# Leaving out the ten filler matmuls between the output projection and the first expert

## The chip, the cores and the metric

The kernel runs on one core of a Trainium2 chip. The metric is the device time of one execution in microseconds (us); of the kernel before there are three runs, and their median counts.

## The reference, cut to what matters

One layer of a streaming encoder is computed in float32 for 512 prompt rows and 64 sample rows of 1024 features. The second half of the layer is a mixture of 32 experts; a router picks one of four groups and two of its eight experts for each row.

```python
def trunk_layer(x, ...):
    h = rmsnorm(x, g1)
    proj = jnp.einsum('bld,dp->blp', h, w_in)
    ...
    mix = jnp.einsum('blm,md->bld', jnp.concatenate([a_out, p_out, s_out], axis=-1), w_out)
    x = x + mix
    x = x + hier_moe(rmsnorm(x, g2), rc_w, rc_b, rf_w, rf_b, w_gate, w_up, w_down)

def hier_moe(x, ...):
    lc = jnp.dot(t, rc_w) + rc_b                    # 4 group logits
    lf = (jnp.dot(t, rf_w) + rf_b)                  # 32 expert logits
    ...                                             # arg max of the group, top 2 in it, softmax: gates
    for g in range(N_GROUPS):
        hg = jnp.einsum('td,edf->tef', t, w_gate[e])
        hu = jnp.einsum('td,edf->tef', t, w_up[e])
        h = jax.nn.silu(hg) * hu * gates[:, g, :, None]
        y = y + jnp.einsum('tef,efd->td', h, w_down[e])
```

## The kernel before, in words

All engines are programmed by hand with semaphores; each engine runs its own instructions strictly in the order written. The stages are: the input projection with the three mixers, the output projection (`output`, L1410), the router logits (`transpose_hn2` L1422 and `logits` L1436), the routing, and then one `turn` for each of the 32 experts.

**The routing** (roughly 207 to 224 us) is a conversation between VectorE and TensorE. VectorE works out which experts each row takes (`Mb`, `memb`). TensorE counts the rows ahead of each one with six short bf16 matmuls (L1464, L1467; semaphore `pos_ps`). VectorE turns the counts into one-hot tables (`onehot_s`). TensorE multiplies these with `onehot_v`, giving the row numbers for each expert (ten matmuls of `rows_of_places`, L1477; `idx_ps`), and later with `onehot_g`, giving the gates (ten more of L1477). VectorE writes `idx`, goes straight on with the gates (`take_gates`) and with rows past 64 of an expert (`blocks_past_first`), and only then copies the first expert's rows out of PSUM (`work(main, 0)`, L1173). GpSimd gathers the rows of expert n by `idx` into `xg` (L595). `transpose_x` (four transposes, L1491) turns them round for the first expert.

**One turn** on TensorE: `gate_up` (32 instructions, L1501; the semaphore `half_ps` after the first 16, `gu_ps` at the end), the home-coming products of the pair before (`send_home`, L1532, from turn 2 on), two transposes (L1512), the transposes of the next expert's rows (L1491), and `down` (16 instructions, L1521; `dn_ps`).

**The weights** of an expert are six loads of 1 MB, 6 MB in all. There are three slots in SBUF. The SyncE queue loads the first three experts ahead; the last two loads of that, `wd` of expert 2 (L498), wait for the first gather (`xg_in[0]`). From expert 3 on, the loads of a slot are issued as TensorE frees it, three times a turn:

```python
sp.wait_ge(main["half_ps"], done)
load_gate_up(n, s, halves=(0,))      # two loads, L492
sp.wait_ge(main["gu_ps"], done)
load_gate_up(n, s, halves=(1,))      # two loads, L492
sp.wait_ge(main["dn_ps"], done)
load_down(n, s)                      # two loads, L498
```

**The fillers** are matmuls of 128 by 512 on the first row tile of `x_sb` into PSUM bank 4, whose result nobody reads. They are issued by `stay_warm(count, x)` (L1275) and take no wait of their own. The tuple `WARM` holds their counts at four places: 3 before the six bf16 matmuls, 2 before the row numbers, 4 before the gates, 1 between the first `transpose_x` and turn 0. Each of the ten is two matmul instructions in the trace. Another tuple, `WARM_START`, does the same at the very start of the kernel and is not touched.

Of the kernel before, what the change touches and what calls it, by code (L numbers as in the profile page):

```python
# [116 lines left out]
def build(nc, x_prompt, x_sample, state_conv, state_pool, norm1_g, w_in, conv_w, pool_w, pool_scale,  # L117
# [250 lines left out]
    ON_ACT = "puc"  # L368

    WARM_START = (3, 1)  # L370
    WARM = (3, 2, 4, 1)

    def evacuated(eng, n):

# [44 lines left out]
    with nc.Block() as block:  # L419
# [848 lines left out]
        def _(pe):  # L1268
            mm = nc.tensor.matmul

            def stay_warm(count, x):


                for _ in range(count):
                    mm(ps[:, 4, :], x[:, 0:P], x[:, 0:512], start=True, stop=True)  # L1275
# [183 lines left out]

            stay_warm(WARM[0], x_sb[:, 0, :])  # L1460
            pe.wait_ge(memb_ready, 1)
# [9 lines left out]
            def rows_of_places(bank, at, width, columns):  # L1471

                for i in range(2 * NT):
                    if bank == 6 and at == 0 and i % NT == 0:
                        pe.wait_ge(onehot_ready, i // NT + 1)
                    n = TOK[i // 2]
                    last = mm(ps[:, bank, at:at + width], onehot_s[0:n, i, :, :].rearrange("p h b -> p (h b)"),  # L1477
                              columns[0:n, i], start=(i == 0), stop=(i == 2 * NT - 1))
                last.then_inc(idx_ps, 1)

            stay_warm(WARM[1], x_sb[:, 0, :])
            pe.wait_ge(rows_ready, 1)
            rows_of_places(6, 0, NE, onehot_v)
            stay_warm(WARM[2], x_sb[:, 0, :])
            pe.wait_ge(gates_ready, 1)
            rows_of_places(6, NE, 2 * NE, onehot_g)

            def transpose_x(S, s, landed, need):
                pe.wait_ge(landed, need)
                for c in range(KD // 2):  # L1490
                    last = nc.tensor.transpose(ps[:, 0, c * P:(c + 1) * P], xg[:, s, c * P:(c + 1) * P], ident)  # L1491
                last.then_inc(S["xT_ps"], 1)
# [81 lines left out]
            transpose_x(main, 0, xg_in[0], 16)  # L1574
            stay_warm(WARM[3], x_sb[:, 0, :])
            for n in range(LAST):
# [55 lines left out]
```

## Time and profile before

| | us |
|---|---|
| median of three runs | 704.45 (703.61 to 705.2) |
| the profiled execution | 703.53 |
| its span, first to last instruction | 701.7 |
| TensorE busy in the span | 661.7 (94%) |
| mean DMA rate over the span | 328 GB/s |

The trace is of one execution; times in it count from the first instruction. PE is TensorE's matmuls, PEld its weight loads, DVE VectorE, ACT ScalarE, POOL GpSimd, SP SyncE; a name with q is the engine's sequencer. "Idle before" is time in which an engine stood still, with what ended it. PEclk is the granted TensorE clock as a share of 2.4 GHz: 1.00 is 2.4, 0.50 is 1.2. The DMA share is the mean busy share of the 16 DMA engines; values a little over 1 come from overlapping packets.

### The profile page before, as it was taken

To read this page: it belongs to the slowest core of one execution; us is meant where nothing else is said; L and a number is where in the kernel's file an instruction comes from. 1 tells how busy PE (TensorE), PEld (TensorE's weight loads), DVE (VectorE), ACT (ScalarE), POOL (GpSimd) and SP (SyncE) were. 2 spreads that over 40 slices of the span, in tenths; PEclk is the share of its full clock that TensorE was granted. 3 is DMA by queue.
4 is the path that set the end of the run, shared out by engine and by line. 5 is a ranking of instruction groups with operands and counts; after the bars stand their busy time and mean duration, and the time that the engine had idled before them with its cause. 6 is when DMAs were issued, how large, how long until landed. Compare 5 with 4: busy or idle time off the path is not lost.

```text
span 701.7 us, 8819 instructions
## 1 busy us (share of the span) xinstructions
PE 661.7 (94%) x3762; PEld 370.3 (53%) x3762; DVE 300.9 (43%) x536; ACT 111.1 (16%) x203; POOL 45.7 (7%) x48
## 2 busy tenths in 40 slices
PE   7999999999988999999999999999999999999982
PEld 4999999887864343443434434434344333334331
DVE  4646238612438243344435433443243433324337
ACT  6421253301320001000000000010000010000005
POOL 2000000000002010001000100010000100000001
PEclk9999999999989999999999999999999999999997
DMA  9940600088148999999999999999999999999953
GB/s 287 336 144 3 240 1 1 1 345 328 78 187 336 412 420 418 421 420 419 417 418 420 420 419 419 420 420 417 419 420 419 418 420 418 420 421 420 418 207 135
DMA packets 45515, 229.82 MB, mean 328 GB/s; under 512 B 7876, under 2 KB 15061, under 8 KB 21155
## 3 DMA queue, kind: packets, MB, share of 16 engines
q1 hardware_dynamic: 42915, 224.52, 79.4%
q0 software_dynamic: 2560, 4.73, 1.9%
q8 instruction: 30, 0.49, 0.3%
q14 instruction: 10, 0.08, 0.0%
HBM read 228.03 MB, written 4.85 MB: 332 GB/s over the span
## 4 chain that ended last, share of the span: by engine, by line
PE 60%; DMA 17%; SPq 15%; DVE 5%; issue 1%; ACT 1%; POOLq 0%; DVEq 0%
PE ps L1501 17%; DMA w<-in_moe_w_up 16%; PE ps L1339 13%; SPq L492 10%; PE ps L1521 9%; PE ps L1410 8%; PE ps L1532 5%; SPq L498 5%; PE ps L1436 1%; PE ps L1512 1%; DVE hexT L1181 1%; DVE x_sb L831 1%; PE ps L1303 1%; PE ps L1305 1%; PE ps L1304 1%
## 5 line engine op out<-in xcount | busy, mean ns | idle before, releaser
L1501 PE MATMUL ps<-w,xT 128*64 128x512 f32 x1024 | 227.9, 593 | 12.0 <-DMA w<-in_moe_w_up 12.0
L1501 PEld LDWEIGHTS ps<-w,xT 128*64 128x64 f32 x1024 | 72.4, 137 | 161.7 <-issue 138.5
L831 DVE TENSOR_TENSOR x_sb<-ps,x_sb 128x512 f32<-128x512 f32 (+1 forms) x170 | 109.0, 682 | 45.4 <-PE ps L1410 32.7
L1521 PE MATMUL ps<-wd,hexT 128*64 128x512 f32 x512 | 116.9, 598 | 3.0 <-DVE hexT L1181 0.5
L831 DVE TENSOR_TENSOR hexp<-silu_g,ps 128x256 f32<-128x256 f32 x32 | 13.5, 421 | 194.3 <-ACT silu_g L789 194.3
L1521 PEld LDWEIGHTS ps<-wd,hexT 128*64 128x64 f32 x512 | 33.9, 136 | 65.4 <-issue 54.8
L1532 PE MATMUL ps<-y_hi,home 64*128 64x512 f32 (+1 forms) x320 | 66.4, 409 | 1.6 <-DVE y_lo L837 1.6
L1532 PE MATMUL ps<-y_lo,home 64*128 64x512 f32 (+1 forms) x320 | 63.2, 389 | 0.0
L595 POOL DMA_INDIRECT xg<-hn_rows,idx x32 | 36.0, 1124 | 371.8 <-PE ps L1491 353.6
L793 ACT ACTIVATE y_hi<-ps,gate_of 128x512 fp32r<-128x512 f32 x32 | 22.0, 688 | 211.5 <-PE ps L1521 211.5
L1339 PE MATMUL ps<-hT_hi,wi_hi 128*128 128x288 f32 x224 | 48.7, 299 | 0.0
L837 DVE SCALAR_TENSOR_TENSOR y_lo<-ps,gate_of,y_hi 128x512 fp32r<-128x512 f32 x32 | 24.0, 751 | 57.3 <-ACT y_hi L793 57.3
L789 ACT ACTIVATE silu_g<-ps 128x256 f32<-128x256 f32 x32 | 12.3, 385 | 226.4 <-PE ps L1501 226.4
L1339 PE MATMUL ps<-hT_lo,wi_hi 128*128 128x288 f32 x224 | 47.9, 296 | 0.0
L1532 PEld LDWEIGHTS ps<-y_hi,home 64*128 64x128 f32 (+1 forms) x320 | 28.5, 173 | 32.9 <-issue 24.3
L1339 PEld LDWEIGHTS ps<-hT_hi,wi_hi 128*128 128x128 f32 x224 | 36.2, 189 | 0.5
L1339 PEld LDWEIGHTS ps<-hT_lo,wi_hi 128*128 128x128 f32 x224 | 36.1, 189 | 0.0
L1410 PE MATMUL ps<-wo_hi,mix_hi 128*128 128x512 f32 (+1 forms) x80 | 31.5, 394 | 1.1 <-issue 1.1
L1532 PEld LDWEIGHTS ps<-y_lo,home 64*128 64x128 f32 (+1 forms) x320 | 28.7, 174 | 6.8
L1410 PE MATMUL ps<-wo_lo,mix_hi 128*128 128x512 f32 (+1 forms) x80 | 31.2, 390 | 0.0
L1410 PE MATMUL ps<-wo_hi,mixT_lo 128*128 128x512 f32 (+1 forms) x80 | 31.2, 390 | 0.0
L1173 DVE COPY xT<-ps 128x512 f32<-128x512 f32 x32 | 21.7, 678 | 0.1
(205 smaller groups left out, 575.1 us busy)
## 6 DMA issues: line engine op xcount, KB each, us to landing
wd<-in_moe_w_down SPq DMA_DIRECT2D x64, 1024.0 KB, 25.9
w<-in_moe_w_gate SPq DMA_DIRECT2D x63, 1024.0 KB, 25.7
w<-in_moe_w_up SPq DMA_DIRECT2D x63, 1024.0 KB, 26.8
wo<-in_w_out SPq DMA_DIRECT2D x2, 2048.0 KB, 10.8
x_sb<-in_x_prompt SPq DMA_DIRECT2D x4, 512.0 KB, 9.0
hn_rows<-hn2p SPq DMA_DIRECT2D x4, 512.0 KB, 2.7
out<-x_sb SPq DMA_DIRECT2D x4, 512.0 KB, 2.7
wi_v<-in_w_in SPq DMA_DIRECT2D x4, 384.0 KB, 8.1
```

The lines of the kernel that those rows point to most:

```text
L492: sp.dma_start(w1[s][:, a:a + 1, k, :].rearrange("p a k f -> p a (k f)"), (gate_v, up_v)[a][:, bass.ds(e, 1), k.start * F:k.stop * F]).the ...
L498: sp.dma_start(wd[s][:, 2 * half:2 * half + 2, :].rearrange("p (o c) d -> p o (c d)", o=1), down_v[:, bass.ds(e, 1), half, :]).then_inc(la ...
L595: nc.gpsimd.indirect_dma_start(out=out, out_offset=None, in_=hn2_rows, in_offset=bass.IndirectOffsetOnAxis(ap=at, axis=0), bounds_check=2 ...
L793: nc.scalar.activation(y_hi[buf][:], ps[:, 3, :], ACT.Copy, scale=gate).then_inc(S["hi_ready"], 1)
L831: return nc.vector.tensor_tensor(out, a, b, op)
L837: return nc.vector.scalar_tensor_tensor(out, a, s, b, op0, op1)
L1173: nc.vector.tensor_copy(out[:].rearrange("p c s -> p (c s)"), ps[:, 0, :]).then_inc(S["xT_ready"], 1)
L1339: last = mm(ps[:, pair(n) + bank, 0:b - a], w, h[:, k, a:b], start=(k + part == 0), stop=(k == KD - 1 and part == 2))
L1410: last = mm(ps[0:n, turn % 4, :], m[:, k, t], w[:, half, k, :], start=(i + part == 0), stop=(i == KD - 1 and part == 2))
L1501: last = mm(ps[64 * h:64 * h + 64, 1, :], lhs, w1[s][:, :, k, h * (F // 2):(h + 1) * (F // 2)], start=(k == 0), stop=(k == KD - 1))
L1521: last = mm(ps[64 * h:64 * h + 64, 3, :], lhs, wd[s][:, c, h * 512:(h + 1) * 512], start=(c == 0), stop=(c == F // P - 1))
L1532: last = mm(ps[0:n, banks[h], :], home[buf][r, t], y[buf][r, :], start=(i == 0), stop=(i == len(steps) - 1))
```

## The change

```diff
     WARM_START = (3, 1)
-    WARM = (3, 2, 4, 1)
+    WARM = (0, 0, 0, 0)
```

All four calls `stay_warm(WARM[i], x_sb[:, 0, :])` issue nothing, so twenty matmul instructions and their weight loads go. No wait, no semaphore and no other instruction changes.

## Rows read from the trace of the kernel before

**Rows 1.** The page: chain that ended last by engine, and DMA over 40 slices.
```profile
DMA  9940600088148999999999999999999999999953
...
PE 60%; DMA 17%; SPq 15%; DVE 5%; issue 1%; ACT 1%; POOLq 0%; DVEq 0%
```

**Rows 2.** Stretches: busy of each engine, granted clock, DMA share, GB/s.
```profile
219.00:224.50 5.50, 4.66 (x25) 2.63 (x25) 5.16 (x16) 0.00 (x0) 3.12 (x3) 1.00 0.60 166
224.50:227.00 2.50, 2.50 (x16) 0.79 (x14) 2.43 (x7) 0.00 (x0) 0.00 (x0) 1.00 0.97 410
...
620.00:670.00 50.00, 46.63 (x248) 18.83 (x244) 19.34 (x35) 3.91 (x7) 1.26 (x1) 1.00 1.01 419
```

**Rows 3.** SyncE's queue in order of time: start, us, load issued.
```profile
221.94 0.80 SPq L498 DMA_DIRECT2D wd<-in_moe_w_down  x2
227.20 0.33 SPq L492 DMA_DIRECT2D w<-in_moe_w_gate  x1
230.63 0.33 SPq L492 DMA_DIRECT2D w<-in_moe_w_gate  x1
```

**Rows 4.** The two `wd` loads of 221.94: issue to landing.
```profile
DMA to landing us min/median/max: 5.8/7.0/8.2
```

**Rows 5.** Clock around the routing: stretches as in Rows 2.
```profile
202.50:203.00 0.50, 0.50 (x5) 0.50 (x4) 0.00 (x0) 0.50 (x1) 0.00 (x0) 0.50 0.86 188
...
209.00:209.50 0.50, 0.50 (x2) 0.09 (x2) 0.40 (x3) 0.00 (x0) 0.00 (x0) 0.68 0.89 377
```

**Rows 6.** Timeline of 201 to 224 us: start, us, engine, line, operation [idle before].
```profile
201.28 0.70 PE L1422 MATMUL ps<-cst,hn2p 64*128 64x64 f32 x8 [1.98 <-DVE hn2p L837]
201.91 4.98 PE L1436 MATMUL ps<-rw,hn2T 128*128 128x36 f32 x32
206.82 4.07 PE L1275 MATMUL ps<-x_sb 128*128 128x512 f32 x6
212.28 0.26 PE L1464 MATMUL ps<-Mb,tri_b 128*128 128x192 bf16 x1 [1.39 <-DVE Mb L831]
212.37 0.48 PE L1467 MATMUL ps<-Mb,ones_b 128*128 128x160 bf16 x5
214.90 1.47 PE L1477 MATMUL ps<-onehot_v,onehot_s 128*128 128x32 f32 x10
217.54 1.21 POOL L595 DMA_INDIRECT xg<-hn_rows,idx  x1 [3.98 <-DVE idx L834]
219.44 1.71 PE L1477 MATMUL ps<-onehot_g,onehot_s 128*128 128x64 f32 x10
221.97 0.66 PE L1491 MATMUL ps<-cst,xg 128*128 128x128 f32 x4 [0.81 <-DMA xg<-hn_rows,idx]
222.76 0.69 DVE L1173 COPY xT<-ps 128x512 f32<-128x512 f32 x1
223.50 7.09 PE L1501 MATMUL ps<-w,xT 128*64 128x512 f32 x32
```

**Rows 7.** Timeline: the first fillers' weight loads, one for each two instructions.
```profile
207.83 0.34 PEld L1275 LDWEIGHTS ps<-x_sb 128*128 128x128 f32 x1 [0.52 <-issue]
208.69 0.34 PEld L1275 LDWEIGHTS ps<-x_sb 128*128 128x128 f32 x1 [0.52 <-issue]
```

**Rows 8.** Chain of waits: router logits at 2.4 GHz, at 1.2, first `onehot_s`: start, us.
```profile
180.47 1.71 PE ps L1436 x16
...
201.98 4.92 PE ps L1436 x32
...
213.93 0.83 DVE onehot_s L831
```

**Rows 9.** Timeline: eight transposes at 1.2 GHz, then eight at 2.4.
```profile
8.46 1.94 PE L1288 MATMUL ps<-cst,hstage 128*128 128x128 f32 x8 [2.71 <-DVE hstage L837]
...
190.12 1.07 PE L1422 MATMUL ps<-cst,hn2p 128*128 128x128 f32 x8
```

**Rows 10.** The second gather alone (issued 219.05): issue to landing.
```profile
DMA to landing us min/median/max: 3.3/3.3/3.3
```

## The prediction

> **What bounds the kernel now.** I read the chain of waits first [rows 1]: TensorE holds 60% of it, and DMA with SyncE's queue 32%. That is an average over stages, so the stretches come next [rows 2]. From 224.5 us on the DMA engines are full, at 410 to 420 GB/s; the 40 slices (17.5 us each) show it full in every one between 228 and 667 us [rows 1]. An expert is 6.29 MB, so DMA needs 15.0 us for one at 419 GB/s. TensorE is almost as busy, but after about 416 us it is TensorE that waits for weights. So the expert part is one unbroken stream of loads, and what sets the end is when this stream starts and how often it breaks. Just ahead of it is a hole: from 219.0 to 224.5 us DMA moves only 166 GB/s [rows 2], because the three slots are full or reserved. It ends with the `wd` loads at 221.94 (released by the first gather), then the loads at 227.20 (released by the first half of turn 0's `gate_up`) and at 230.63 (released by its end) [rows 3]. Whatever delays 227.20 moves the whole stream, and nothing after it has slack to give back.
>
> Then the clock [rows 5, 6]. TensorE stands still for 1.98 us before 201.28 and then does short router work. The clock is at 1.2 GHz from 202.5 us and returns to 2.4 at about 209.3 (0.68 is the mean of the half microsecond in which it rises), 2.5 us after the first fillers began at 206.82. From there to the experts it stays at 2.4.
>
> **The change, step by step.** What goes are twenty matmul instructions of at most 0.43 us each. Since TensorE works in order, a filler could only cost time where the next real operation was ready earlier. VectorE had the first half of `onehot_s` at 213.93 + 0.83 = 214.76 [rows 8] and the row numbers began at 214.90 [rows 6]: 0.14 us. At the gates I take the same, 0.15, and ahead of turn 0 0.05 (the copy of `xT` ends at 222.76 + 0.69 = 223.45, turn 0 starts at 223.50). These are the only direct gains; the first two enter the sum below, the third is too small to.
>
> What is added is a low clock. Without the fillers TensorE has no work from the end of the logits at 206.8 to 212.28, then 0.57 us (212.28 to 212.85), 1.47 and 1.71 us of small matmuls with holes between them, and four transposes [rows 6]. A stretch of 1.98 us idle and short work took the clock down before; I see nothing that would bring it up here. So the routing's matmuls run at 1.2 GHz. Their price: a row of the same sort, the logits, takes 1.71/16 = 0.107 us each at 2.4 and 4.92/32 = 0.154 at 1.2, a factor 1.44 [rows 8]; transposes take 1.07 us for eight against 1.94, a factor 1.8 [rows 9]. No row shows the f32r one-hots at 1.2, so the bounds are 1.44 and 2; I take 1.6, between the two measured.
>
> - Six bf16 matmuls: 0.57 x 0.6 = +0.35. VectorE waits for them, so `onehot_s` comes 0.35 later.
> - Row numbers: -0.14 + 0.35 + 1.47 x 0.6 (0.9): `idx` is 1.1 late.
> - The gather leaves at 218.65 instead of 217.54. It took 4.4 us (217.54 to 221.92); the second one, issued at 219.05 when the load queue had drained, took 3.3 [rows 10]. So it lands at about 221.95 to 222.1 and the `wd` loads keep their time within 0.2. Bound: +1.1, if 4.4 holds.
> - VectorE's own work between `idx` and the copy of `xT` follows `idx` without a pause and ended just ahead of that copy, at 222.7; it shifts by 1.1 to 223.8.
> - Gates: ready 1.1 later, and 1.71 x 0.6 = 1.0 longer, less 0.15: they end at 223.1 instead of 219.44 + 1.71 = 221.15. The four transposes follow in order at a factor 1.8: 0.66 becomes 1.2, so they end at 224.3. This is later than VectorE's 223.8 and sets the copy of `xT`, which was at 222.76: at 224.35.
> - So turn 0 starts 1.6 us late, at 225.1 instead of 223.50. With 1.44 for all, it is 0.8; with 2 for all, 3.25.
>
> Then the clock must come back inside `gate_up`. At 2.4 GHz its 32 instructions take 7.09 us, 0.22 each [rows 6]; at 1.2 GHz fillers of the same length have their weight loads 0.86 us apart for two instructions, 0.43 each [rows 7]. So each microsecond at the low clock loses half a microsecond. How long it lasts no row shows for this place. The fillers had it back after 2.5 us; the sparse logits ahead of them did not bring it back in 4.3 us (202.5 to 206.8) [rows 5, 6]. I take 3.4, the middle: a loss of 1.7. Bounds: 1.2 us (loss 0.6) and the whole first half at 1.2 GHz (6.9 us, loss 3.4).
>
> So the loads of 227.20 are issued 1.6 + 1.7 = 3.3 us late. Does DMA have something left to do meanwhile? The `wd` loads land 5.8 and 8.2 us after their issue [rows 4], that is at 227.7 and 230.5, the later one on an engine that lags, while the stream does not break. So there is a slack of between 0 and 1.5 us; most engines are done near 228.5, and new loads need over 1 us to flow, so I take 0.5. The sum is 3.3 - 0.5 = **+2.8 us**. At the end nothing changes: the last load and the tail behind it move as they are.
>
> The Trainium skill (TensorE: Matmul & The Clock Gate, section Terms) prices a low clock as its time times one half at 1.2 GHz. Over the 19 us added here (209.3 to 228.5) that estimate gives 9.6 us, since it takes every such microsecond as TensorE work. The trace agrees on half speed, by the pace of the fillers [rows 7], not on full work, by the idle time above.
>
> The profiled execution took 703.53 us, its span 701.7; the median is 0.92 above the former. The shift is the same for both: 706.3 there, and 704.45 + 2.8 = 707.25 for the median, rounded to 707.3.
>
> **The rivals.**
>
> *The slack takes it all (not slower).* The mechanism: the lagging DMA engine still works on `wd` until 230.5, and if it is the one that ends last in the whole stream, then 1.5 us of delay at the loads of 227.20 cost nothing. It decides when that delay is below about 1.5 to 2 us: with a factor 1.44 (+0.8) and the clock back after 1.2 to 2 us (+0.6 to +1.0), the cost is -0.1 to +0.3; with slightly larger terms up to +1.2. That gives 704.4 to 705.6. For: the landing at 230.5 [rows 4]. Against: the clock's return so fast would beat every return that the trace shows with fillers. Chance 0.14.
>
> *The low clock holds through the whole first `gate_up`.* Then it takes 13.8 us instead of 6.9. The first half loses 3.4, and the loads of 230.63 come 6.9 us after those of 227.20, whose 2.1 MB last only 5.0 us: another hole of 1.9. Sum 1.6 + 3.4 - 0.5 + 1.9 = +6.4: 710.9. For: the logits show 4.3 us of TensorE work without a rise [rows 5, 6]. Against: `gate_up` is as dense as the fillers. Chance 0.16.
>
> *The clock does not fall, or comes back unaided.* Then only the 0.2 to 0.3 of direct gains is left, and 704.2 comes out. For: it stayed at 2.4 through the routing's short matmuls and idle times of 1.39 and 0.81 us [rows 6]. Against: over 5 us without any work from 206.8, after it had already fallen. Chance 0.03.
>
> *Every low microsecond costs half.* As a mechanism of this kernel: TensorE would have to be the bound from 209.3 us on, with work to fill all of it: +9.6, or 714.1. Against: without the fillers TensorE would be idle more than half of 209.3 to 223.5. This is the skill's rule above. Chance 0.03.
>
> **How the numbers follow.** The forecast of +1.5 to +4.5 has 0.62 and gives the predicted time; 0.02 is left for a faster kernel by something unseen. The range leaves out the lowest part of the slack case, the unchanged clock, and the rule: 704.8 to 711.0. A measurement of this kernel tells about 0.2%, 1.4 us, from no change. Slower by more: 0.62 + 0.16 + 0.03 = 0.81. Within: 0.14 + 0.03 = 0.17. Faster: 0.02.
>
> **What would show it.** In the profile after: a granted clock of 0.50 from about 202.5 to near 228.5 without a break; the row numbers at 2.4 us instead of 1.47 for ten; turn 0 starting near 225.1; its 32 matmuls in about 8.8 us; the first loads of L492 behind it near 230.5; a hole of some 3 us in DMA around 229 to 231; then full DMA to the end, everything behind it late by the same 3 us. I would be wrong if the stream showed no hole, if later loads ran faster, or if the clock were up before turn 0.

## The result and the profile after

| | before | after |
|---|---|---|
| median of the first comparison, us (4 runs each) | 704.27 (703.61 to 705.2) | 708.43 (707.02 to 709.6) |
| ratio, 95% interval | | 1.0057 (1.0035 to 1.0079) |
| median of the second comparison, us | 706.83 (33 runs, 703.55 to 708.97) | 708.59 (12 runs, 705.46 to 710.71) |
| ratio, 95% interval | | 1.0026 (1.0005 to 1.0047) |
| the profiled execution, us | 703.53 | 707.02 |
| its span, us | 701.7 | 705.2 |
| mean granted TensorE clock | 0.987 | 0.972 |

The kernel became slower: by 4.2 us in the first comparison, by 1.8 us in the second, by 3.5 us between the two profiled executions. The forecast was +2.8, to 707.3 us.

The clock first. Stretches of the kernel after, with the columns of [rows 2]:

```profile
209.00:219.00 10.00, 3.25 (x16) 2.90 (x16) 7.06 (x27) 1.49 (x2) 0.72 (x1) 0.50 0.99 416
219.00:224.50 5.50, 3.38 (x14) 2.99 (x14) 4.97 (x20) 0.00 (x0) 3.31 (x3) 0.50 0.42 97
224.50:228.00 3.50, 2.65 (x7) 0.77 (x8) 3.22 (x7) 0.00 (x0) 1.00 (x1) 0.50 0.96 377
228.00:229.00 1.00, 1.00 (x6) 0.38 (x4) 0.97 (x3) 0.00 (x0) 0.00 (x0) 0.62 1.02 426
229.00:230.00 1.00, 1.00 (x8) 0.28 (x5) 0.80 (x3) 0.00 (x0) 0.00 (x0) 1.00 0.92 375
230.00:233.50 3.50, 3.50 (x18) 1.12 (x16) 0.00 (x0) 0.00 (x0) 0.00 (x0) 1.00 0.58 159
233.50:240.00 6.50, 6.42 (x38) 3.22 (x36) 2.45 (x7) 0.38 (x1) 1.02 (x1) 1.00 1.01 429
```

The granted clock is 0.50 (1.2 GHz) up to 228.75 us, where before it was back at about 209.3 [rows 5]. In the 10 us from 209 TensorE has only 3.25 us of work. Then look at the last two columns: DMA is nearly full from 224.5 to 230, has a hole from 230.0 to 233.5 (159 GB/s), and is full again behind it. Before, there is no such hole:

```profile
230.00:235.00 5.00, 4.92 (x30) 2.74 (x28) 2.44 (x7) 0.38 (x1) 1.02 (x1) 1.00 1.01 406
```

The timeline of the routing, against [rows 6]:

```profile
201.97 5.48 PE L1436 MATMUL ps<-rw,hn2T 128*128 128x36 f32 x32
212.84 0.34 PE L1464 MATMUL ps<-Mb,tri_b 128*128 128x192 bf16 x1 [5.39 <-DVE Mb L831]
215.75 2.40 PE L1477 MATMUL ps<-onehot_v,onehot_s 128*128 128x32 f32 x10 [2.05 <-DVE onehot_s L831]
219.31 1.20 POOL L595 DMA_INDIRECT xg<-hn_rows,idx  x1 [5.18 <-DVE idx L834]
221.12 2.48 PE L1477 MATMUL ps<-onehot_g,onehot_s 128*128 128x64 f32 x10 [2.97 <-DVE onehot_g L831]
223.53 1.11 PE L1491 MATMUL ps<-cst,xg 128*128 128x128 f32 x4
224.75 0.69 DVE L1173 COPY xT<-ps 128x512 f32<-128x512 f32 x1 [0.26 <-PE ps L1491]
225.49 8.68 PE L1501 MATMUL ps<-w,xT 128*64 128x512 f32 x32 [0.85 <-DVE xT L1173]
```

Ten row-number matmuls take 2.40 us instead of 1.47, ten gates 2.48 instead of 1.71, four transposes 1.11 instead of 0.66; turn 0's `gate_up` starts at 225.49 instead of 223.50 and takes 8.68 us instead of 7.09.

SyncE's queue, against [rows 3]:

```profile
222.75 0.80 SPq L498 DMA_DIRECT2D wd<-in_moe_w_down  x2
230.79 0.33 SPq L492 DMA_DIRECT2D w<-in_moe_w_gate  x1
234.22 0.33 SPq L492 DMA_DIRECT2D w<-in_moe_w_gate  x1
```

The loads that start the stream go out at 230.79 instead of 227.20, 3.59 us late. Whether that is what arrives at the end is read from the chain of waits. The last time that TensorE waits for weights there is in the turn before the last, before and after:

```profile
631.09 26.82 DMA w<-in_moe_w_up
657.95 3.65 PE ps L1501 x16
...
634.72 26.63 DMA w<-in_moe_w_up
661.39 3.65 PE ps L1501 x16
```

From there TensorE works without a wait for weights, and 16.7 us later, in every profile, the last sixteen matmuls of the last `gate_up` start. That is at 678.11 us after, and at 674.65 before: 3.46 us late.

```profile
678.11 3.61 PE ps L1501 x16
```

From the issue of expert 3's first loads to that point it is 447.45 us before and 447.32 after. I call these two points A and E below. E is not the landing of a load that TensorE waits for; where an expectation below speaks of 447.3 us to the landing of the last load, it is this point that is meant. Between these two executions the whole loss lies ahead of A.

### The profile page after: what moved, and what is told of

The parts are those of the page before. It is cut to its first block, busy times and chain, and to the rows that moved or that the text cites. A ratio compares the mean times of both kernels' runs of the same rounds, so it can differ in the third digit from the quotient of the medians.

```text
span 705.2 us, 8779 instructions
## 1 busy us (share of the span) xinstructions
PE 657.8 (93%) x3742; PEld 369.4 (52%) x3742; DVE 300.8 (43%) x536; ACT 111.1 (16%) x203; POOL 45.6 (6%) x48
## 4 chain that ended last, share of the span: by engine, by line
PE 61%; DMA 17%; SPq 15%; DVE 5%; issue 1%; ACT 1%; DVEq 0%
PE ps L1501 18%; DMA w<-in_moe_w_up 15%; PE ps L1339 13%; SPq L492 10%; PE ps L1521 9%; PE ps L1410 8%; PE ps L1532 6%; SPq L498 4%; DMA x_sb<-in_x_prompt 1%; PE ps L1436 1%; PE ps L1512 1%; DVE hexT L1181 1%; DVE x_sb L831 1%; PE ps L1477 1%; PE ps L1303 1%
## 5 line engine op out<-in xcount | busy, mean ns | idle before, releaser
L1501 PE MATMUL ps<-w,xT 128*64 128x512 f32 x1024 | 230.9, 600 | 11.2 <-DMA w<-in_moe_w_up 10.3
```

The costliest lines, as they stand in the source:

```text
L1501: last = mm(ps[64 * h:64 * h + 64, 1, :], lhs, w1[s][:, :, k, h * (F // 2):(h + 1) * (F // 2)], start=(k == 0), stop=(k == KD - 1))
```

## The experiments

Each was compared with the kernel before on its own chip. Doses and delays are read from A and E of the profiled execution, since executions of one and the same kernel spread by some 5 us; the medians stand beside them. All points in one table, in us:

| kernel | A | E | E - A | median, this / before | lowest, this / before |
|---|---|---|---|---|---|
| before | 227.20 | 674.65 | 447.45 | | |
| after | 230.79 | 678.11 | 447.32 | 708.43 / 704.27 | 707.02 / 703.61 |
| again | 229.32 | 676.63 | 447.31 | 708.59 / 706.83 | 705.46 / 703.55 |
| late_issue | 231.34 | 678.35 | 447.01 | 707.47 / 706.83 | 706.91 / 703.55 |
| plus4 | 230.71 | 678.19 | 447.48 | 706.97 / 706.83 | 706.52 / 703.55 |
| plus8 | 234.14 | 681.41 | 447.27 | 710.24 / 706.83 | 709.65 / 703.55 |
| look_a | 227.84 | 676.30 | 448.46 | 705.18, one run | |
| look_b | 227.72 | 676.00 | 448.28 | 704.88, one run | |
| early_only | 229.90 | 677.32 | 447.42 | 706.71 / 706.76 | 705.75 / 703.51 |
| late_only | 231.81 | 679.09 | 447.28 | 707.66 / 706.76 | 706.66 / 703.51 |
| wd_early | 231.60 | 678.90 | 447.30 | 710.28 / 704.71 | 707.81 / 703.54 |
| wd_early_none | 233.96 | 681.15 | 447.19 | 710.44 / 704.71 | 709.65 / 703.54 |
| gap2 | 228.33 | 675.74 | 447.41 | 706.79 / 704.71 | 704.61 / 703.54 |
| wd_copy | 228.72 | 676.20 | 447.48 | 705.41 / 704.58 | 703.77 / 703.71 |

**Is it TensorE's time or the start of the stream?** Only one wait of SyncE is moved, TensorE is left alone:

```diff
-                sp.wait_ge(main["half_ps"], done)
+                sp.wait_ge(main["gu_ps" if n == NSLOT else "half_ps"], done)
                 load_gate_up(n, s, halves=(0,))
```

> All ten fillers are kept; only SyncE's wait for expert 3's first two weight loads is moved from the middle of turn 0's gate_up to its end, so these loads are issued about 3.4 us later (230.6 instead of 227.2 us) while TensorE, its clock and the routing are untouched. Theory of the load stream: the expert part is one gap-free stream whose start is set by these two loads, so the time goes up by 3.4 us less the slack that DMA still has there (0 to 0.5 us): +2.9 to +3.4. Rival, TensorE's own time is what is lost: nothing changes, 0 to +0.3. Rival, a slack of 1.5 us: +1.9.

```profile
231.34 0.33 SPq L492 DMA_DIRECT2D w<-in_moe_w_gate  x1
...
678.35 3.61 PE ps L1501 x16
```

The fillers are all there, turn 0 runs at 2.4 GHz, and still E is 3.7 us later than in the profile of before, nearly all of A's 4.1 (0.7 of which is a later turn 0, behind logits that ended later). It answers the rival of TensorE's own time: late loads alone do it. The lowest execution rises by 3.4 us, as expected. The median does not: it rises by 0.6 us only, 1.0024 (1.0005 to 1.0044), where 2.9 to 3.4 was expected.

**Delay without a low clock.** More fillers right before turn 0:

```diff
-    WARM = (3, 2, 4, 1)
+    WARM = (3, 2, 4, 9)      # plus8; plus4 has (3, 2, 4, 5)
```

> All ten fillers are kept and eight more stand ahead of turn 0, at the full clock: 8 x 0.43 = 3.4 us more before the first gate_up, with no low clock anywhere that the kernel before does not have. Theory of the load stream: +2.9 to +3.4 us, as for the change itself though the clock is high; the DMA hole behind the wd loads of expert 2 grows by the same. Rival, the price of the change is the low clock as such, over all of its 19 us: 0 to +0.5 here. Rival, a slack of 1.5 us: +1.9.

> All ten fillers are kept and four more stand ahead of turn 0, 4 x 0.43 = 1.7 us. The half dose tells the slack: with none the time goes up by 1.7 us, with 0.5 us by 1.2, with the 1.5 us that the lagging DMA engine could give by 0.2.

```profile
234.14 0.33 SPq L492 DMA_DIRECT2D w<-in_moe_w_gate  x1
...
681.41 3.61 PE ps L1501 x16
```

The dose was twice what I wrote: A moved by 6.94 us with eight fillers, which is sixteen instructions of 0.43 us at 2.4 GHz (I had taken 0.43 for a whole filler). E moved by 6.76. So, held against the first profile of before, a microsecond at A is a microsecond at E also without any low clock. plus8 has 1.0058 (1.0035 to 1.0080), +3.4 us in the median, +6.1 in the lowest. plus4 moved A by 3.51, E by 3.54, its lowest execution by 3.0, its median by 0.1 (1.0019, 0.9999 to 1.0040). Profile and lowest execution follow A; the median follows only part of it. In the medians the first 3.5 us of delay (plus4) cost next to nothing, and the next 3.4 (from plus4 to plus8) cost 3.3. The spread tells the same: from the lowest execution to the median it is 3.3 us before, and 0.5 and 0.6 in plus4 and plus8. So either a typical execution of before has its A some 3 us later than its profiles, or it hides as much delay as that; these runs do not tell which.

**The change once more.**

> The changed kernel once more, without any filler, to hold its spread against the clock's return. Theory: between +2.8 and +4.3 us over the kernel before, and each execution's time differs with how late the clock is back in the first gate_up: 32 matmuls of 7.1 us at the high clock, 8.7 in the profile at hand, up to 10.

```profile
201.87 4.20 PE L1436 MATMUL ps<-rw,hn2T 128*128 128x36 f32 x32
...
214.37 2.40 PE L1477 MATMUL ps<-onehot_v,onehot_s 128*128 128x32 f32 x10 [2.05 <-DVE onehot_s L831]
...
224.12 8.59 PE L1501 MATMUL ps<-w,xT 128*64 128x512 f32 x32 [0.85 <-DVE xT L1173]
```

The low clock costs the same here (2.40, 8.59), but the clock fell later, at about 203.3 us instead of 201.4, so the last logits took 4.20 us instead of 5.48 and everything came 1.4 us earlier: A is 229.32. The median gain of the fillers on this chip is 1.8 us, below the range that I gave.

**Two more profiles of the kernel before**, unchanged.

> The kernel before, unchanged, for another profile, since its times spread from 703.6 to 709.0 us on this chip. Theory: in the slower executions too it is the issue of expert 3's first two loads that comes later than 227.2 us, and from there to the landing of the last load it is 447.3 us as in every profile so far; what delays it is the clock, low in part of the routing or of the first gate_up although the fillers stand there. Rival: the loads are issued at 227.2 to 228 us and the stream itself takes up to 5 us longer.

> The same once more, for a further execution. Theory: time = issue of expert 3's first loads + 447.3 + 27 + 1.8 us, within 0.5 us, whatever the issue is. Rival: the interval of 447.3 differs with the time.

```profile
202.07 5.48 PE L1436 MATMUL ps<-rw,hn2T 128*128 128x36 f32 x32
...
224.15 7.09 PE L1501 MATMUL ps<-w,xT 128*64 128x512 f32 x32 [0.90 <-DVE xT L1173]
...
676.30 3.61 PE ps L1501 x16
```

Here the logits took 5.48 us, as in the profile of after, with the fillers in place. So this is the profile to hold against it: turn 0 starts at 224.15 against 225.49 (+1.34 from the routing), A is 227.84 against 230.79 (+2.95). But E - A is 448.46 and 448.28 in these two, 0.8 to 1.5 more than everywhere else, so of A's 2.95 and 3.07 only 1.8 and 2.1 arrive at E. Both expectations missed by that: for look_b, 1.1 us instead of 0.5, and of the 1.65 us by which look_a is slower than the first profile, 1.0 lies in the stream, as its rival has it. In the three profiles of before the second `wd` load lands 3.3 us after A, and DMA moves 403 to 408 GB/s in the 10 us from A; in the profile after it is 1.4 us and 356 GB/s, so some 0.5 MB less was still to come there, 1.2 us of the stream. That fits a slack of about 1 us when A is so early; the first profile of before, with the earliest A of all and 447.45, speaks against a fixed one. I leave it open.

**Which fillers matter.** The first two places alone, then two fillers at the third place alone:

```diff
-    WARM = (3, 2, 4, 1)
+    WARM = (3, 2, 0, 0)      # early_only; late_only has (0, 0, 2, 0)
```

> The fillers of the first two places are kept (3 and 2), those of the last two (4 and 1) left out. Theory: the row numbers run at the full clock (1.5 us for ten), then TensorE is idle for some 3 us, so the clock is low again by the first gate_up, which takes about 8.7 us instead of 7.1, its first half 1.7 us more: the loads of expert 3 go out near 229 to 229.5, about +1.7 to +2.0 us over an execution of before with the clock up, and 1.3 to 1.6 less than the changed kernel. Rival, the clock stays up once raised: +0.0. Rival, the routing's matmuls are no part of the cost: as the changed kernel.

```profile
218.00:219.00 1.00, 0.00 (x0) 0.00 (x0) 0.86 (x5) 0.00 (x0) 1.00 (x1) 0.55 0.67 261
...
228.00:229.00 1.00, 1.00 (x6) 0.28 (x4) 0.43 (x3) 0.00 (x0) 0.00 (x0) 0.83 0.76 312
```

```profile
215.30 1.47 PE L1477 MATMUL ps<-onehot_v,onehot_s 128*128 128x32 f32 x10
219.75 2.48 PE L1477 MATMUL ps<-onehot_g,onehot_s 128*128 128x64 f32 x10 [2.97 <-DVE onehot_g L831]
...
224.12 9.16 PE L1501 MATMUL ps<-w,xT 128*64 128x512 f32 x32 [0.85 <-DVE xT L1173]
```

The first fence is of stretches, the second of the timeline. The row numbers run at 2.4 GHz (1.47 us), then TensorE stands still and the clock falls at about 218 us; gates (2.48) and `gate_up` (9.16) are slow. Turn 0 starts when it does in look_a (224.12 and 224.15), whose logits took as long but whose row numbers began 0.25 us later; so the slow gates and transposes cost 0.2 us here, and A's +2.06 is the low clock in the first half of `gate_up`. Against after (225.49) the two early places save 1.37 us of start. The median, though, is that of before on that chip (1.0001, 0.9979 to 1.0023), where +1.7 to +2.0 was expected.

> Only two fillers are kept, at the third place, ahead of the gates. Each is two instructions of 0.86 us at the low clock, so they take 3.4 us from about 218.2 us and end 0.5 us after the gates could start; the clock is back about then. Theory: the row numbers cost their 0.9 us at the low clock, the counts 0.3, the fillers 0.5, while the gates and the first gate_up run at the full clock: the loads of expert 3 go out near 228.5 to 229, +1.3 to +1.8 us. If the clock needs longer to come back, up to +3.5, as the changed kernel.

```profile
217.84 3.78 PE L1275 MATMUL ps<-x_sb 128*128 128x512 f32 x4
220.88 2.84 PE L1477 MATMUL ps<-onehot_g,onehot_s 128*128 128x64 f32 x10
225.62 9.58 PE L1501 MATMUL ps<-w,xT 128*64 128x512 f32 x32 [0.85 <-DVE xT L1173]
```

A miss: 3.4 us of dense fillers, followed by the sparse gates, did not bring the clock back; `gate_up` is the slowest of all, 9.58 us, and A the latest, 231.81, of those with the wd loads in place and no added fillers. In this profile the two fillers pay nothing back. The median is 0.9 us above before, 1.0020 (0.9999 to 1.0041): unclear.

**The rival of the slack: take the unfinished `wd` loads away.** First by issuing them earlier, with and without fillers:

```diff
-            sp.wait_ge(xg_in[0], 16)
+            sp.wait_ge(idx_ready, 1)
             load_down(2, 2)
```

> All ten fillers are kept; the two wd loads of expert 2 wait for the row numbers (idx_ready, about 216.7 us) instead of the landing of the first gather (about 221.9 us), so DMA has no hole there and has finished them well before expert 3's first loads are issued. Theory of the slack: in most executions (not in the profiled ones) the wd loads are still unfinished on a lagging DMA engine when expert 3's loads are issued, and this hides 1 to 3 us of any delay; with the wd loads early the time is set by that issue alone: 703.5 to 704.5 us, 2 to 3 us below the median of before, if the first gather lands as before; if the gather now shares DMA and lands 1 to 2 us later, 705 to 706. Rival, the spread of before has nothing to do with the wd loads: median as before, about 706.8.

> The same early wd loads, and no filler (the change). Theory of the slack: without it the change costs its full 3.3 to 3.6 us over the run with fillers and early wd loads, about 707 to 708 us. Rival, the slack lies elsewhere: the difference of the two is again about 1.8 us, as between the changed kernel and before on the same chip.

```profile
217.08 0.80 SPq L498 DMA_DIRECT2D wd<-in_moe_w_down  x2
217.93 1.21 POOL L595 DMA_INDIRECT xg<-hn_rows,idx  x1 [3.98 <-DVE idx L834]
225.12 1.12 PE L1491 MATMUL ps<-cst,xg 128*128 128x128 f32 x4 [3.58 <-DMA xg<-hn_rows,idx]
```

The first gather now shares DMA with 2.1 MB and lands 7.2 us after its issue instead of 4.4, with a spread of executions from 707.8 to 713.3: 1.0072 (1.0050 to 1.0095). That drowned the question. It does show why these loads wait for the gather, and E - A stays 447.30 and 447.19. Between the two kernels A moves by 2.4 us and E by 2.3, but the medians differ by only 0.2 (710.28 and 710.44): neither the 3.3 to 3.6 of the theory nor the 1.8 of the rival. Then without those loads at all:

```diff
-            sp.wait_ge(xg_in[0], 16)
-            load_down(2, 2)
...
+            nc.scalar.copy(wd[2][:], wd[1][:])      # on ScalarE, behind the first gather's landing
```

> All ten fillers are kept. The two wd loads of expert 2 (2.1 MB, issued at 221.9 us) are left out; ScalarE, idle there, copies expert 1's w_down into their place instead, so expert 2 computes with the wrong w_down and 2.1 MB fewer are loaded. DMA then has nothing left to do when expert 3's first loads are issued near 227.2 us. Theory of the slack: in most executions of before, unfinished wd loads hold the stream up and hide a delay of that issue; without them the time is near the lowest executions of before, 703.5 to 704.7 us, with a narrow spread, whatever the chip. Rival, the slower executions of before are slow in the stream itself or in the routing: the same median and the same spread as before on the same chip.

```profile
223.00:224.00 1.00, 1.00 (x4) 0.30 (x4) 1.00 (x3) 1.00 (x1) 0.65 (x1) 0.59 0.00 0
224.00:225.00 1.00, 1.00 (x4) 0.24 (x2) 1.00 (x2) 1.00 (x1) 0.35 (x1) 0.50 0.00 0
225.00:226.00 1.00, 1.00 (x4) 0.24 (x2) 0.97 (x5) 0.89 (x2) 0.00 (x0) 0.50 0.42 127
```

The theory that `wd` loads make the spread fell: the spread is as wide as before (703.8 to 709.5 against 703.7 to 708.4), ratio 1.0005 (0.9986 to 1.0025), and E - A is 447.48 with no `wd` loads to wait for. The rows, stretches of this kernel, show something else. TensorE's program is that of before, all ten fillers included, yet the clock fell in this execution at about 223 us and was low in the first `gate_up`; A is 228.72. TensorE had waited 1.25 us for the gather just ahead, against 0.81 in the first profile of before. So ten fillers do not hold the clock in every execution of this kernel; that the same happens in before is not shown, as ScalarE and DMA do other work here.

**A version to beat both.** Two fillers more, in TensorE's idle time ahead of the last logits, into a free PSUM bank:

```diff
             logits(2)
+            stay_warm(2, x_sb[:, 0, :], 3)
             transpose_hn2(4)
```

> All ten fillers kept and two more in the 1.98 us in which TensorE waits for the last normalised tile ahead of the last router logits (199.3 to 201.3 us), into PSUM bank 3. Two fillers are 1.7 us at the full clock. Theory: the clock is then not lowered at 200 to 203 us, the last 32 logit instructions take 3.4 us instead of 4.2 to 5.5, and the whole routing and with it expert 3's first loads come 1 to 2 us earlier; the time falls by 0 to 2 us, less where the wd loads set the start of the stream. If logits alone are too sparse to hold the clock, nothing changes.

```profile
215.50 1.20 POOL L595 DMA_INDIRECT xg<-hn_rows,idx  x1 [3.98 <-DVE idx L834]
...
221.71 1.11 PE L1492 MATMUL ps<-cst,xg 128*128 128x128 f32 x4 [2.59 <-DMA xg<-hn_rows,idx]
...
224.46 7.26 PE L1502 MATMUL ps<-w,xT 128*64 128x512 f32 x32
```

The logits did get faster (3.19 us for 32) and the gather left 2.0 us earlier, at 215.50. But it met the load queue still full and landed at 221.7, as ever. TensorE waited 2.59 us for it, the clock fell at about 221.4 us, and turn 0 started at 224.46, later than before. 1.0022 (1.0005 to 1.0039): slower. No version here beats the kernel before.

## Why the prediction was right, point by point

- **The stream sets the end, and A sets the stream.** Shown for the profiled executions: E - A is between 447.0 and 447.5 us in twelve of fourteen, with A from 227.20 to 234.14, the clock high or low, the fillers there or not. The two others, 0.8 to 1.5 us longer, are both of before, so the change costs E 1.8 to 3.5 us, by which profile of before one takes. The forecast of 2.8 lies inside.
- **The routing's price.** Row numbers +0.93 (predicted 0.9), counts 0.86 instead of 0.57 us (212.84 to 213.70; +0.3, predicted 0.35), gates +0.77 (1.0), transposes +0.45 (0.5). Turn 0 started 1.99 us late, of which 0.6 are the logits, longer in this execution because the clock fell 1.0 us earlier than in the profile of before; against look_a, with equal logits, it is 1.34 (predicted 1.6). The difference is in the gates and transposes: the prediction has them add 0.5 to the 1.1 of `idx`, and early_only shows that 0.2 of it reaches turn 0.
- **The clock's return.** 3.3 us into `gate_up`, predicted 3.4; 1.6 us lost, predicted 1.7. In again it is 1.5, in early_only 2.07, in late_only 2.5: the bound of 0.6 was too kind. The 3.4 was the middle between two rows of other work, and in early_only and late_only the clock came back 4.2 and 5.1 us into `gate_up`; that it came so close is in part luck.
- **The `wd` loads** went out 0.81 us late, not within 0.2; the gather itself took 3.4 us as expected (3.3), it was issued later than I had it. The load queue had not drained at 219.05, as I wrote of before: its last load, issued at 206.92, landed at 220.8. No harm came of either.
- **The slack.** I took 0.5 us; between the two profiles that I had and got, it is 0.13, against look_a and look_b 1.1 and 1.0, and if the medians of plus4 and late_issue are read as slack, about 3. So the size is not settled. That unfinished `wd` loads are its cause in the typical execution is refuted by wd_copy: without them median and spread are those of before. For the 1 us of look_a and look_b they may still be the cause. This rival was given 0.14; both comparisons rose by more than the 1.2 us that it allows.
- **Pace of a filler.** I read the weight loads of [rows 7] as one for two instructions. It is one for each: an instruction takes 0.86 us at 1.2 GHz and 0.43 at 2.4. The 0.22 at 2.4 GHz that I held against 0.43 is of `gate_up`, where two instructions run side by side, so two slips gave the right factor of two: luck. The sum did not hang on more, but the doses of plus4 and plus8 were twice what I wrote.
- **The rule of the Trainium skill** (TensorE: Matmul & The Clock Gate, section Terms) that the low time times one half is lost: from 209.3 to 228.75 us that estimate gives 9.7 us. The spans differ by 3.5. The trace agrees on half speed in `gate_up` (1.6 us lost in 3.3) and not on the sum, as TensorE was idle for half of the stretch (busy 10.0 of 19.75 us from 209.0) and not all of its slower work was waited for.
- **The size in the median.** +4.2 and +1.8 us in two comparisons, the forecast between them. In the second, executions of before spread up to 709 us, and its median is 2.6 us higher. That the clock falls at turn 0 in some of them is my reading of wd_copy, where it did with the same TensorE program; three profiles of before itself show it high. The mean granted clock, which is on record for every execution, bears this out only in part. In the 33 of before the slower half has 0.9832 and the faster 0.9859, which I estimate at 3.8 us more at 1.2 GHz, worth at most 1.9 of the 2.3 us between the halves; on the chip of look_a it is at most 0.7 of 2.9. In again both halves have 0.971 and are still 2.7 us apart, so there the spread is not the clock's. Why medians follow A only in part (late_issue, plus4, early_only) is not settled: only the profiled execution of each kernel can be looked into, and none of before that took over 705.2 us was.

## What to carry to other kernels

Work that computes nothing can still be on the path: look not at what it delays but at which state it leaves for what comes behind it, and price that state only where TensorE has work. In a stage bound by an unbroken stream of loads, find the one issue that starts the stream and measure from there to the end; a microsecond ahead of it can count whatever engine loses it, but check in the medians that it does. And take more than one profile before calling a few microseconds an effect, where the same kernel spreads by five.

## What was not expected of the hardware

- 3.4 us of dense fillers at 1.2 GHz, followed by sparse matmuls, did not raise the clock (late_only, where it rose 5.1 us after turn 0 had begun); in again and after it rose 3.1 and 3.3 us after turn 0 had begun.
- With all ten fillers in place the granted clock still fell at 223 us in one profiled execution (wd_copy) and not in another six that have the same TensorE instructions up to there (before, look_a, look_b, late_issue, plus4, plus8). It fell too in gap2 and wd_early, at 221.4 and 224.6 us, in waits of 2.6 and 3.6 us for the gather. Where the clock falls also moved from 200 to 203 us between executions, which alone shifts the routing by up to 1.3 us through the logits (4.20 to 5.48 us for 32).
- A gather of the first expert's rows takes 3.3 to 4.4 us from issue to landing when the load queue is nearly drained, 6.2 us when it is issued 2 us earlier into a fuller one (gap2), and 7.2 with two more loads in it (wd_early).
